# Two-layer streaming encoder on one Trainium2 core: modulation sets accumulated in one PSUM bank each, and the first squares moved ahead of the lambda chain

**Profiler page.** One profiled execution on the slowest core, in us unless ns is written; L12 is line 12 of the kernel. 1 busy time (PEld: TensorE's weight loads), 2 busy tenths in 40 slices (PEclk: granted clock), 3 DMA queues, 4 the chain that ended last, 5 costly groups with the idle time before them and its releaser, 6 DMA issues.

```text
span 1813.6 us, 25634 instructions
## 1 busy us (share of the span) xinstructions
PE 1696.4 (94%) x9272; PEld 971.4 (54%) x9272; DVE 861.0 (47%) x2513; ACT 280.8 (15%) x645; POOL 112.4 (6%) x115
## 2 busy tenths in 40 slices
PE   5999998999999999988999888878999999999996
PEld 2664576544444444435776877756544444444443
DVE  3206425455545554435672664335445554555444
ACT  2134313100100010003112112102100010001001
POOL 0000001000000000000000322000100000000000
PEclk9999789999999999998999899779999999999998
DMA  9967853699999999994331000033889999999993
GB/s 390 335 257 298 319 209 134 228 421 419 420 419 417 409 419 420 419 406 168 124 132 70 1 1 1 3 150 121 307 338 419 419 420 411 407 419 419 420 420 135
DMA packets 81235, 528.08 MB, mean 291 GB/s; under 512 B 13104, under 2 KB 13632, under 8 KB 20400
## 3 DMA queue, kind: packets, MB, share of 16 engines
q1 hardware_dynamic: 68256, 496.14, 67.0%
q0 software_dynamic: 9024, 20.03, 3.0%
q10 hardware_dynamic: 3824, 10.20, 1.6%
HBM read 533.04 MB, written 5.86 MB: 297 GB/s over the span
## 4 chain that ended last, share of the span: by engine, by line
PE 84%; DMA 8%; DVE 4%; issue 2%; ACT 1%; POOL 0%; SPq 0%; ACTq 0%; DVEq 0%
PE ps L665 21%; PE ps L463 14%; PE ps L709 12%; PE ps L692 11%; DMA ring<-in_wexp 4%; DMA arena<-in_wexp 3%; PE ps L649 3%; PE ps L426 3%; PE ps L612 2%; DVE arena L1267 2%; PE ps L922 1%; PE ps L435 1%; PE ps L925 1%; PE ps L443 1%; PE ps L532 1%
## 5 line engine op out<-in xcount | busy, mean ns | idle before, releaser
L1273 DVE SCALAR_TENSOR_TENSOR x<-ps,mod,x 128x256 f32<-128x256 f32 (+1 forms) x1024 | 329.1, 363 | 189.3 <-PE ps L709 120.3
L665 PE MATMUL ps<-arena 128*32 128x512 f32 (+2 forms) x1456 | 309.1, 609 | 8.4 <-DMA arena<-in_wexp 8.3
L709 PE MATMUL ps<-arena 128*128 128x288 f32 x960 | 264.8, 417 | 6.4 <-DVE x L1273 4.2
L709 PEld LDWEIGHTS ps<-arena 128*128 128x128 f32 x960 | 172.0, 189 | 139.6 <-issue 94.2
L665 PE MATMUL ps<-ring,arena 128*64 128x512 f32 (+1 forms) x976 | 211.4, 597 | 2.1 <-DMA arena<-in_wexp 2.1
L463 PE MATMUL ps<-h,ring 128*128 128x288 f32 x768 | 196.5, 417 | 2.1 <-ACT h L1022 2.1
L463 PEld LDWEIGHTS ps<-h,ring 128*128 128x128 f32 x768 | 149.0, 195 | 45.5 <-issue 4.2
L665 PEld LDWEIGHTS ps<-arena 128*32 128x32 f32 (+2 forms) x1456 | 92.6, 128 | 150.7 <-issue 150.2
L1267 DVE TENSOR_TENSOR arena<-ps,arena 128x256 f32<-128x256 f32 (+6 forms) x153 | 56.1, 373 | 211.5 <-issue 171.6
L692 PE MATMUL ps<-ring,arena 128*64 128x512 f32 (+2 forms) x624 | 134.4, 620 | 11.2 <-DMA ring<-in_wexp 11.2
L1590 DVE COPY arena<-ps 128x512 f32<-128x512 f32 x60 | 41.5, 692 | 172.2 <-PE ps L692 167.0
(11 more groups left out here) (273 smaller groups left out, 1640.1 us busy)
## 6 DMA issues: line engine op xcount, KB each, us to landing
arena<-in_wexp SPq DMA_DIRECT2D x210, 1024.0 KB, 23.3
ring<-in_wexp SPq DMA_DIRECT2D x180, 1024.0 KB, 23.1
ring<-in_wmod SPq DMA_DIRECT2D x48, 1024.0 KB, 9.6
ring<-in_win SPq DMA_DIRECT2D x26, 1024.0 KB, 4.9
ring<-in_wout SPq DMA_DIRECT2D x8, 1024.0 KB, 4.8
h_rows<-arena ACTq DMA_DIRECT2D x4, 512.0 KB, 2.6
x<-in_x ACTq DMA_DIRECT2D x1, 1152.0 KB, 16.1
out_y<-h SPq DMA_DIRECT2D x2, 576.0 KB, 2.8
```

What stands on the lines that cost most here:

```text
L665: last = mm(ps[2][w, :], xgT[:, r % 2, 4 * q + k, w], unit(("gu", l, s0 + i, q))[:, k * 512:(k + 1) * 512], start=(q == 0 and k == 0), sto ...
L709: mm(ps[ADD_BANKS[c]][:, 0:T], yb[:, r % 2, c * 128:(c + 1) * 128], onehot[:, r % 2, :], start=True, stop=True).then_inc(sem["add_ps"], 1)
L1273: return V.scalar_tensor_tensor(out=o, in0=a, scalar=s, in1=b, op0=op0, op1=op1)
```

**Old kernel.**

- median of 3 runs: 1817.68 us (1815.89 to 1819.21)
- profiled execution, span first to last instruction: 1813.6 us
- mean granted PE clock, share of full speed: 0.954
- PE busy: 1696.4 us (94%)
- DVE busy: 861.0 us (47%)
- ACT busy: 280.8 us (15%)
- moved by DMA: 528.08 MB, mean 291 GB/s
- modulation matmuls, L426: 384 instructions, 57.5 us busy

**Reference program.**

```
cond = silu(c)                                    # one vector of 1024 for each of the two groups
mod  = cond @ w_mod[l] + b_mod[l]                 # 6144 values per layer and group
sh1, sc1, gt1, sh2, sc2, gt2 = split(mod, 6)
h = rmsnorm(x, norm1_g[l]) * (1 + sc1) + sh1
y = mixer(h)                                      # layer 0: RG-LRU + chunk-band attention
x = x + gt1 * y
h = rmsnorm(x, norm2_g[l]) * (1 + sc2) + sh2
x = x + gt2 * moe(h)                              # 64 experts, 8 per token, and a shared one
```

**Patch.** A set of blocks now adds up in one bank. `MOD_SETS` has three: blocks 0 to 3 of layer 0, blocks 4 to 11 of layer 0, and all 12 of layer 1. `condT` is wider: its two columns stand at 22 and 23 among zeros, and each block takes a window of 32 columns in which the two lie at another place, so block i of a set lands in columns 2i and 2i + 1 of the 32 rows of each part, and all others add zero there. A set is evicted once and turned once, with 8, 16 or 24 columns of a table `foldc`, which DVE makes with one reduction of `ident`. `condT` and `foldc` lie in the arena. The third tile of the value projection moves from bank 6 to 3, since bank 6 now holds layer 1's set during the attention.

Among the first eight units, PE's sum of squares moves from behind unit 3 to behind unit 5. On DVE the squares stand first; the lambda chain is behind the first normalization. On ACT the Exp of that chain stands behind the first shifts, ahead of nine load issues.

```
-            def mod_unit(l, n, bank):
+            def mod_unit(a, n):
+                l, b0, b1 = MOD_SETS[a]
                 b, q = n // 2, n % 2
+                at = 2 * (MOD_B - 1 - (b - b0))
                 wait_unit(pe, ("mod", l, n, 0))
                 for k in range(4):
-                    last = mm(ps[bank][32 * k:32 * k + 32, :], condT[:, 4 * q + k, :],
-                              unit(("mod", l, n, 0))[:, k * 512:(k + 1) * 512], start=(q == 0), stop=(q == 1),
-                              tile_position=(0, 32 * k))
+                    last = mm(ps[MOD_BANK[a]][32 * k:32 * k + 32, :], condT[:, 4 * q + k, at:at + 32],
+                              unit(("mod", l, n, 0))[:, k * 512:(k + 1) * 512], start=(n == 2 * b0),
+                              stop=(n == 2 * b1 - 1), tile_position=(0, 32 * k))
...
-            def mod_turn(l, b, bank):
-                pe.wait_ge(sem["mod_row"], MOD_B * l + b + 1)
+            def mod_turn(a):
+                pe.wait_ge(sem["mod_row"], a + 1)
+                if a == 0:
+                    pe.wait_ge(sem["fold"], 1)
+                w = 2 * (MOD_SETS[a][2] - MOD_SETS[a][1])
                 for q in range(4):
-                    last = mm(ps[bank][:, (4 * b + q) * 2:(4 * b + q) * 2 + 2], modrow[:, b % 2, q * 128:(q + 1) * 128],
-                              C("fold"), start=True, stop=True)
+                    last = mm(ps[TURN_BANK[a]][:, q * 2 * MOD_B:q * 2 * MOD_B + w], modrow[:, a % 2, q * 128:(q + 1) * 128],
+                              foldc[:, 0:w], start=True, stop=True)
...
-            for b in range(MOD_FIRST):
-                if b >= 2:
-                    pe.wait_ge(sem["mod_row"], b - 1)
-                mod_unit(0, 2 * b, b % 2)
-                mod_unit(0, 2 * b + 1, b % 2)
-                if b == 1:
+            for n in range(2 * MOD_FIRST):
+                mod_unit(0, n)
+                if n == 5:
                     pe.wait_ge(sem["ld_rest"], 32)
                     sum_squares(0)
-                if b:
-                    mod_turn(0, b - 1, 2)
-            mod_turn(0, MOD_FIRST - 1, 2)
+            mod_turn(0)
...
             project("in", 0, 16, 0, h, "proj_ev", 0, mod0, gate)
-            mod_turn(0, MOD_B - 1, 7)
+            mod_turn(1)
...
-                if n == 1:
-                    pe.wait_ge(sem["mod_row"], MOD_B + 1)
...
                 if n + MOD_AHEAD < MOD_U:
-                    mod1(n + MOD_AHEAD)
+                    mod_unit(2, n + MOD_AHEAD)
...
-            act.wait_ge(sem["lamn"], 1)
-            L(A(lamw[:, 1, :], lamw[:, 0, :], ACT.Exp), "lame")
...
+            norm_root(0)
+            mod_rows(0)
             for c in range(KC):
                 shift(0, 0, 0, c)
+            act.wait_ge(sem["lamn"], 1)
+            L(A(lamw[:, 1, :], lamw[:, 0, :], ACT.Exp), "lame")
...
-                if n % 2 and n + MOD_AHEAD < MOD_U:
-                    mod_rows(1, (n + MOD_AHEAD) // 2, 6)
+                if n + MOD_AHEAD == MOD_U - 1:
+                    mod_rows(2)
...
+            for c in range(KC):
+                square(c)
+            L(V.reduce_sum(foldc, ident.rearrange("p (k c) -> p c k", k=4)[:, 0:2 * MOD_B, :], AX.X), "fold")
```

More of the change, by code:

```diff
@@ L123 @@
 MOD_FIRST = 4
+MOD_SETS = [(0, 0, MOD_FIRST), (0, MOD_FIRST, MOD_B), (1, 0, MOD_B)]
+MOD_BANK = [0, 4, 6]
+TURN_BANK = [2, 7, 7]
+V_BANKS = [4, 5, 3]
 def in0_units():
@@ L531, in _ @@
                     for k in range(4):
-                        last = mm(ps[4 + j][0:P, :], h[:, kq * 4 + k, t0:t0 + P],
+                        last = mm(ps[V_BANKS[j]][0:P, :], h[:, kq * 4 + k, t0:t0 + P],
                                   unit(("in", 0, 8 + kq, 0))[:, k * 512:(k + 1) * 512],
@@ L1022, in shift, with mod_rows @@
                 A(h[:, c, a1:b1], h[:, c, a1:b1], ACT.Identity, bias=mod[:, l, 24 * which + c, 1:2]).then_inc(sem["h"], 1)
-            def mod_rows(l, b, bank):
-                act.wait_ge(sem["w_used"], MOD_U * l + 2 * (b + 1))
-                if b >= 2:
-                    act.wait_ge(sem["mod_t"], MOD_B * l + b - 1)
-                A(modrow[:, b % 2, :], ps[bank][:, :], ACT.Copy).then_inc(sem["mod_row"], 1)
-            for b in range(MOD_FIRST):
-                mod_rows(0, b, b % 2)
-                if b == 0:
-                    norm_root(0)
+            def mod_rows(a):
+                l, b0, b1 = MOD_SETS[a]
+                act.wait_ge(sem["w_used"], MOD_U * l + 2 * b1)
+                if a == 2:
+                    act.wait_ge(sem["mod_t"], 1)
+                A(modrow[:, a % 2, :], ps[MOD_BANK[a]][:, :], ACT.Copy).then_inc(sem["mod_row"], 1)
+            norm_root(0)
+            mod_rows(0)
             for c in range(KC):
                 shift(0, 0, 0, c)
+            act.wait_ge(sem["lamn"], 1)
+            L(A(lamw[:, 1, :], lamw[:, 0, :], ACT.Exp), "lame")
             act.dma_start(biasP0, t["biasP0"]).then_inc(sem["ld_att"], 16)
@@ L1090, in _ @@
             A(vtm[:, 0, :], ps[4][:, :], ACT.Copy).then_inc(sem["v_ev0"], 1)
-            for b in range(MOD_AHEAD // 2):
-                mod_rows(1, b, 3)
             for n in range(24):
@@ L1299, in _, with vectors, apply_norm @@
             L(V.tensor_copy(xpad[:, :, SEG:SEG + 3], M("astate").rearrange("p (c j) -> p c j", c=4)))
+            def vectors(a, norms):
+                l, b0, b1 = MOD_SETS[a]
+                nb = b1 - b0
+                dve.wait_ge(sem["mod_t"], a + 1)
+                turned = ps[TURN_BANK[a]][:, 0:8 * MOD_B].rearrange("p (q c) -> p q c", q=4)[:, :, 0:2 * nb]
+                bias = M("bmod")[:, l * 48 + 4 * b0:l * 48 + 4 * b1].rearrange("p (b q) -> p q b", q=4)
+                L(tt(mod[:, l, 4 * b0:4 * b1, :].rearrange("p (b q) g -> p q b g", q=4),
+                     turned.rearrange("p q (b g) -> p q b g", g=2),
+                     bias.unsqueeze(3).broadcast_to([128, 4, nb, 2]), ALU.add))
+                for w in norms:
+                    g_ = M("norms")[:, (2 * l + w) * 8:(2 * l + w + 1) * 8].unsqueeze(2).broadcast_to([128, KC, 2])
+                    L(stt(scale1[:, l, w, :, :], mod[:, l, 24 * w + 8:24 * w + 16, :], 1.0, g_, ALU.add, ALU.mult))
+            def apply_norm(k, l, which):
+                dve.wait_ge(sem["rms"], k + 1)
+                L(V.reciprocal(rms[:, :], rms[:, :]))
+                if k == 0:
+                    vectors(0, (0,))
+                for c in range(KC):
+                    if l is None:
+                        L.go(stt(h[:, c, :], x[:, c, :], M("norms")[:, 32 + c:33 + c], rms[:, :], ALU.mult, ALU.mult), "h")
+                        continue
+                    for g, (a, b) in enumerate(GROUPS):
+                        L.go(stt(h[:, c, a:b], x[:, c, a:b], scale1[:, l, which, c, g:g + 1], rms[:, a:b],
+                                 ALU.mult, ALU.mult), "hs" if g else None)
+            apply_norm(0, 0, 0)
             lam = M("alam")
@@ L1354, in _ @@
             L(ts(hh[:, :, 0:T], hh[:, :, 0:T], 0.044715, 1.0, ALU.mult, ALU.add))
-            vectors(0, 7, MOD_B, 16, 48, (1,))
+            vectors(1, (1,))
             dve.wait_ge(sem["ld_att"], 16 * 9)
@@ L1418, in residual @@
                     square(i)
-            vectors(1, 7, MOD_B, 0, 48, (0, 1))
+            vectors(2, (0, 1))
             residual(0, 0)
```

56 lines of the change are left out of this document (12 added, 44 removed).

**Predicted.** TensorE's own instruction stream was taken as the bound ahead of the output projection, transfers at the start. Gains of 3.8 us (start), 6.0 (in-projection) and 24.2 (attention) made 34.0 off 1817.7: 1784 us, range 1777 to 1799.

**After the run.** The edit saved 1.7% of the run time.

The changed kernel took 1785.04 us (median of four runs, 1784.81 to 1789.93), the kernel before 1816.9 us in four runs on the same chip: a ratio of 0.9828, 95% interval 0.9815 to 0.9841. The forecast was 1784, the range 1777 to 1799. The kernel ran twice more beside the experiments, with medians of 1782.96 and 1787.19; all thirteen executions lie between 1781.4 and 1791.2, with a mean of 1785.3. I judge those in the profile, by the distance between two events, and not by totals.

What follows compares the result with a forecast made beforehand.

Steps and rivals of the forecast that it cites:

- The forecast's own case: Whole kernel: full clock holds through attention iteration 21 once the turns are gone; 34.0 us off, 1784 us, chance 0.62.
- unit 5 then starts near 24.8: Start: PE waits for unit 5's transfer until near 24.8 us, so the squares start at 26.2; part of 3.8 us gained.
- the root and its reciprocal end near 34.2, before the turn does: Start: these small operations finish before the turn and so add nothing ahead of the first projection at 37.3 us.
- No earlier than before: Start: PE's sum of squares starts at 26.2 us, no sooner than in the kernel before.
- PE meets only when it wants that bank back four tiles later, some 10 us on: In-projection: nine transfer starts on ACT delay its first eviction by about 1.5 us, costed at nothing.
- Turns at full clock: Attention: nine turns of 0.98 us each removed at full clock, 8.8 us gained.
- Unit 2 no longer waits for the eviction of units 0 and 1: Attention: that eviction of 0.61 us and 0.25 of issue no longer hold PE, 0.9 us gained.
- The lost cover in iteration 3: Attention: DVE's `ycat` multiply of 1.22 us in iteration 2 loses its cover; 0.9 us counted back.
- The 1.0 us of small waits: Attention: small waits in the other iterations, where DVE has some 0.3 us of slack, counted as a loss.
- The clock: Attention's last tile: full clock through iteration 21 saves 10.8 us, iterations 22 and 23 1.2, turns there 4.4.
- Do weights arrive?: Attention: the ring's transfers keep ahead of PE with 3 us margin at the smallest; failure would cost 4 us.
- Rivals B, C and D: B: transfers or softmax pace first tile, 1788, 0.06; C: clock falls there, 1831, 0.03; D: nothing moves, 1817, 0.02.

Runs made afterwards that it cites:

- the lambda chain first: The changed kernel with the casts and lambda chain, and its Exp on ACT, back ahead of the squares: 1789.6 us, ratio 0.9847.
- the early gate loads: The changed kernel with the four small gate weight loads issued by ACT behind Silu instead of behind its shifts: 1785.6 us, ratio 0.9825.
- the version with units at the end: The changed kernel with no modulation unit ahead of the attention loop, a dummy Sqrt and a later layer-0 turn: 1779.84 us, ratio 0.9796.
- with all turns: The changed kernel with eleven dummy two-column turns in attention iterations 0, 2 ... 20, without their evictions: 1804.31 us, ratio 0.9918.
- the control: The changed kernel unaltered, run again as reference beside the first experiments: 1782.96 us, ratio 0.9813.
- its repeat: The changed kernel unaltered, run once more beside the later experiments: 1787.19 us, ratio 0.9826.
- the squares-only kernel: The kernel before with only its eight squares moved ahead of the casts and lambda chain: 1815.05 us, ratio 0.9992.
- early turns: The changed kernel with eight dummy two-column turns in attention iterations 0 to 14, ahead of the last tile: 1795.76 us, ratio 0.9876.
- late ones: The changed kernel with three dummy two-column turns in iterations 16, 18 and 20, in the last tile: 1800.07 us, ratio 0.9918.

**Why the prediction was right, and where it was off.**

The forecast's own case came true. In the profile 30.6 us went, against 34.0 in the sum: 1.0 less at the start, 0.2 more in the in-projection, 1.3 less in the attention, 1.3 in the rest. That the median still came within 1.1 us of the forecast is partly luck: I took 4.1 us as the work around the span, by setting the median of the runs against the span of one of them, where within one execution it is 1.8. These 2.3 us hid most of the 3.4 by which the sum was too large.

**Start, 3.8 predicted, 2.85 measured** in this profile. The step "unit 5 then starts near 24.8" failed. By the rows a unit came every 2.5 us after 20.18, which is 25.2 for two more; it was 25.29. I had shaded it towards the case that the unit rode ahead. The squares then took 5.16 us, for 5.5. The step "the root and its reciprocal end near 34.2, before the turn does" failed too: I had left out the table load. In the kernel before it lay at 22.38 us, ahead of the wait for the sum; now it follows the sum of squares, and the reciprocal ends at 36.24. That an earlier function had run in between is not the reason: with the lambda chain first, Exp ran at 21.7 and the root's table was still loaded behind the sum, at 30.57. What goes with the place is what the program has ahead of the root: with one wait there (the kernel before, the early gate loads) the load ran ahead of it, with two in a row (the changed kernel, lambda first) behind the second. No run tests this. The turn was late as well, 36.0, so this cost only 0.2 us. "No earlier than before", which the sum said of the squares, was right, and the kernel with the lambda chain first confirms what follows from it: with the turns and evictions gone, the order of the squares has no part in the gain, though in the kernel before it would have brought as much. The 1.0 us that was missing lies within the scatter of the start. Seven profiles have this same start, and their first projection comes at 36.34 to 38.33 us, on average 3.6 us sooner than in the one profile of the kernel before; the squares take 4.14 to 5.26 us in them.

**In-projection, 6.0 predicted, 6.2 measured.** From first projection to value projection 92.7 us before, 86.5 now. Of it the turn of 1.07 us and the eviction of 0.61 stand uncovered as forecast (0.98 and 0.6), and the low clock at its start is 3.4 us long instead of 6.9. That ACT's transfer starts cost nothing was a step that failed in two of the three profiles of the changed kernel: 0.9 and 1.2 us of wait. "PE meets only when it wants that bank back four tiles later, some 10 us on" was the right place with the wrong size, since I had put the nine starts and the delay by them at 1.5 us, and two of them alone took 4.8 and 5.7.

**Attention, 24.2 predicted, 22.9 measured,** item by item from the two chains:
1. Turns at full clock: 0.89 us each, not 0.98. I read this as weights of the first product that had been loaded beside the turn, which no run isolates. What the chains show is that the products take 0.33 us behind a turn in the first tile of the kernel before and 0.42 without, 0.81 and 0.90 in the last. Over nine turns 0.8 us less than predicted.
2. "Unit 2 no longer waits for the eviction of units 0 and 1", 0.9, was 0.2. I read the eviction's 0.61 and 0.25 of issue off the chain. But before, PE ran scores and transposes beside it, as it does now in the 0.68 us from 147.75 to 148.42; the waits view of the kernel before had 0.3 us. A step of the chain is not a wait of the engine.
3. The lost cover in iteration 3, 0.9, was 0.2, by the waits view of the changed kernel:

```profile
PE ps L550 <- DVE arena L1257: 0.2, 1, 0.2
```

   The 1.0 us of small waits did not come at all. Items 1 to 3 made 6.8 us up to the last tile's first turn (8 x 0.98 + 0.9 - 0.9 - 1.0); it was 7.0. The errors cancel, which is luck.
4. The clock. An iteration of the last tile takes 2.76 us for 2.7 predicted, and iterations 17 to 21 with their two turns gave 27.39 - 13.80 = 13.6 us, where the step had 10.8 + 3.6. Iterations 22 and 23 took 3.81 us, for 4.0. The last turn is the step that failed: I gave it 0.98, at full clock, and it takes 1.83. Iterations 22 and 23 wait 1.4 us for ACT, and the clock falls at 206.70, as the turn begins. That its width costs nothing was right: eight instructions of 24 columns take 1.00 us at full clock in the version with units at the end, those of 2 columns 0.98. The Trainium skill's figure ("TensorE: Matmul & The Clock Gate", section "LDWEIGHTS (loading the stationary operand)"), by which a turn is estimated at 0.86 us, is under both. What a turn gave back when it went, the 0.89 us of item 1, is close to it, so "the trace has 0.98, and that decides" took the wrong one of two durations.

The mechanism behind item 4, which I had given 0.62 against 0.27, is the one that the experiments confirm: the turn and not the narrow products. PE's busy share tells nothing of it: with all turns it is 51.10 of 51.10 us ahead of the fall.

**Do weights arrive?** They did. PE has no wait for the ring between 145 and 207 us, at 404 GB/s. Rivals B, C and D did not come; of the oscillation that the Trainium skill describes ("TensorE: Matmul & The Clock Gate", section "HAM oscillation — how this bites in real kernels") this stage shows nothing: its one fall comes at its end.

**Rest, nothing predicted but 3 us either way.** In fourteen profiles it takes 1571.5 to 1580.4 us, over the same code, and the values stand in three groups: four of 1571.5 to 1571.9, five of 1573.3 to 1574.6, five of 1579.6 to 1580.4. The time at 1.2 GHz goes with them: by the clock of the profiles, added up behind the start of the output projection, it is 119 to 121 us in the first group, 123 to 131 in the second and 143 to 147 in the third. The windows view of the control (rest 1571.5), then that of its repeat (1579.6):

```profile
900.00:1085.00 185.00, 166.72 (x1085) 143.75 (x1084) 93.06 (x170) 38.03 (x71) 36.81 (x28) 0.97 0.09 31
1085.00:1135.00 50.00, 42.81 (x425) 37.64 (x424) 15.95 (x50) 8.12 (x22) 4.97 (x11) 0.69 0.01 2
1135.00:1781.70 646.70, 602.06 (x3196) 305.25 (x3194) 318.85 (x965) 70.62 (x139) 35.06 (x36) 0.96 0.83 337
```

```profile
900.00:1085.00 185.00, 168.01 (x1041) 144.38 (x1041) 90.81 (x167) 37.22 (x69) 36.76 (x28) 0.94 0.09 32
1085.00:1135.00 50.00, 43.87 (x421) 38.44 (x419) 16.71 (x49) 8.61 (x22) 4.95 (x11) 0.62 0.01 3
1135.00:1789.40 654.40, 609.32 (x3243) 312.05 (x3242) 320.67 (x970) 70.85 (x140) 34.97 (x36) 0.96 0.81 333
```

The same program has a mean clock of 0.97 and 0.69 in the first two stretches here and 0.94 and 0.62 there. Set side by side instruction by instruction, the repeat falls back by 3.3 us where the control is between 932 and 975 us, where layer 1's in-projection ends and its delta rule begins, and by 5.4 between 1034 and 1139, in the delta rule, where PE is busy for some 43 of 50 us. No single stretch orders the groups: from 1085 to 1135 the clock was 0.76 in the first profile of the changed kernel, whose rest is 3 us longer than the control's with 0.69. What decides it I did not find out. It also leaves the total of the squares-only kernel unexplained.

**What to carry to other kernels.**

When a busy TensorE loses its full clock, look at what it ran just ahead of the fall: three groups of two-column matmuls of a microsecond each, among other narrow ones, cost 11 to 12 us more than themselves, and merging them into one behind the loop bought that back. A step of the chain is a wait only if the waits view says so too; and an instruction that is removed gives back its length less what ran faster behind it, here 0.98 less 0.09 us. Where the rest of a program scatters by 9 us, judge a part by the distance between two events of the profile.

**What I had not expected of the hardware.**

- A small transfer's start can keep the engine that issues it from its next instruction: 4.8 and 5.7 us at 49 to 59 us, while the big weight loads ran, 0.7 us for the same instruction at 8 us.
- A table load can stand behind the wait of the instruction that wants it or ahead of it: 1.28 us at 32.39, right when the sum arrived, after 24.13 us idle, in the changed kernel; at 22.38 and at 10.95, 8.05 and 20.58 us ahead of it, in the kernel before and in the one with early gate loads. A dummy use of the function ahead of the wait takes it off that path.
- With turns of two columns the clock stays up in the tiles with wider work and falls in the last one, with PE busy nearly all the time in both (65.42 of 66.70 us with early turns, 45.78 of 46.30 ahead of the fall with late ones).
